# Within-chunk scores of a gated linear attention: computed transposed, chunk by chunk, instead of in pairs of chunks with a transpose

**Profiler page.** How to read it: one execution, slowest core, us unless ns; L and a number is a source line. 1 busy time by engine, 2 the same in 40 slices (tenths; PEclk the granted TensorE clock), 3 DMA queues, 4 the chain that set the end, 5 groups by cost and what they waited for, 6 DMA issues and landing times.

```text
span 1462.1 us, 26972 instructions
## 1 busy us (share of the span) xinstructions
PE 1176.5 (80%) x11325; PEld 749.6 (51%) x11325; DVE 501.1 (34%) x1162; ACT 342.7 (23%) x988; POOL 13.4 (1%) x21
## 2 busy tenths in 40 slices
PE   6999999798687767677689999997977776777674
PEld 5878885444343333333377888844433333333332
DVE  2463442453232322223235545325423232223222
ACT  1346730121111111111114467101211111111111
POOL 1000000000000000000010000000000000000000
PEclk9999999799898998989889999998999998999897
DMA  9723354599999999999963233565999999999993
GB/s 306 265 87 115 116 231 190 209 426 424 425 427 424 428 424 429 424 427 422 404 211 115 87 119 131 224 266 226 424 424 426 425 427 424 428 424 428 424 425 146
DMA packets 65460, 468.18 MB, mean 320 GB/s; under 512 B 5048, under 2 KB 7152, under 8 KB 32624
## 3 DMA queue, kind: packets, MB, share of 16 engines
q1 hardware_dynamic: 64192, 466.30, 78.0%
q0 software_dynamic: 464, 0.82, 0.3%
q10 hardware_dynamic: 736, 0.06, 0.0%
HBM read 466.11 MB, written 1.05 MB: 320 GB/s over the span
## 4 chain that ended last, share of the span: by engine, by line
PE 57%; DMA 16%; DVE 12%; issue 10%; ACT 4%; SPq 0%; ACTq 0%; DVEq 0%
PE score L656 16%; DMA late<-in_w_expert_up 16%; PE unit L459 12%; PE unit L456 7%; PE turn L678 6%; DVE yaT L1442 6%; PE out L610 2%; PE unit L610 2%; PE turn L670 2%; DVE ft L1444 1%; DVE yaT L1443 1%; ACT qT L996 1%; PE score L539 1%; PE score L594 1%; PE unit L582 1%
## 5 line engine op out<-in xcount | busy, mean ns | idle before, releaser
L656 PE MATMUL score<-ring,qT 128*32 128x256 f32 x2816 | 195.7, 438 | 118.2 <-issue 116.8
L656 PEld LDWEIGHTS score<-ring,qT 128*32 128x32 f32 x2816 | 113.5, 126 | 199.0 <-issue 167.0
L1441 DVE TENSOR_SCALAR yaT<-yaT 64x256 f32<-64x256 f32 x64 | 18.2, 285 | 556.1 <-ACT qT L996 556.1
L459 PE MATMUL unit<-hT,ring 128*128 128x256 f32 x896 | 199.0, 380 | 0.0
L459 PEld LDWEIGHTS unit<-hT,ring 128*128 128x128 f32 x896 | 168.2, 190 | 24.8 <-issue 3.0
L656 PE MATMUL score<-late,qT 128*32 128x256 f32 x1280 | 91.8, 447 | 52.3 <-issue 28.9
L640 PE MATMUL score<-xn,ft 128*32 128x256 f32 x1024 | 129.7, 637 | 0.0
L995 ACT ACTIVATE yaT<-score 64x256 f32<-64x256 f32 x64 | 24.1, 377 | 436.7 <-PE score L656 436.7
L1442 DVE RECIPROCAL yaT<-yaT 64x256 f32<-64x256 f32 x64 | 111.7, 1745 | 2.2
L456 PE MATMUL unit<-ring,hT 128*128 128x256 f32 x448 | 102.5, 390 | 1.9 <-DVE hT L1181 1.6
L656 PEld LDWEIGHTS score<-late,qT 128*32 128x32 f32 x1280 | 51.7, 127 | 91.6 <-issue 75.8
(11 more groups left out here) (216 smaller groups left out, 1241.0 us busy)
## 6 DMA issues: line engine op xcount, KB each, us to landing
ring<-in_w_expert_gate SPq DMA_DIRECT2D x44, 2048.0 KB, 33.9
ring<-in_w_expert_up SPq DMA_DIRECT2D x44, 2048.0 KB, 38.4
ring<-in_w_expert_down SPq DMA_DIRECT2D x44, 2048.0 KB, 37.1
ring<-in_w_in SPq DMA_DIRECT2D x20, 2048.0 KB, 19.5
late<-in_w_expert_gate SPq DMA_DIRECT2D x20, 2048.0 KB, 33.5
late<-in_w_expert_up SPq DMA_DIRECT2D x20, 2048.0 KB, 38.0
gate<-in_w_expert_down SPq DMA_DIRECT2D x20, 2048.0 KB, 36.7
ring<-in_w_out SPq DMA_DIRECT2D x4, 2048.0 KB, 7.8
```

Source lines behind the costliest of these rows:

```text
L459: m = pe.matmul(b[:, 256 * a:256 * a + 256], w[:, c, c0 + P * a:c0 + P * a + P], hT[:, c, :], start=(c == 0), stop=(c == KC - 1))
L656: m = pe.matmul(part(HB, b)[32 * q:32 * q + 32, :], hs[:, b, c % 2, c // 2, :], (wg, wu)[q // 2][:, c, 256 * (q % 2):256 * (q % 2) + 256], ...
```

**Old kernel.**

| | before |
|---|---|
| time, median of 3 runs (lowest to highest) | 1457.7 us (1455.53 to 1463.97) |
| the profiled execution's own time | 1463.97 us |
| its span | 1462.1 us |
| PE, PEld busy | 1176.5 us (80%), 749.6 us (51%) |
| DVE, ACT busy | 501.1 us (34%), 342.7 us (23%) |
| DMA moved | 468.18 MB, mean 320 GB/s |
| chain that ended last | PE 57%, DMA 16%, DVE 12%, issue 10%, ACT 4% |

**Reference program.**

```python
def _gla_chunkwise(q, k, v, logf):            # L = 256, DK = DV = 128, 4 heads, HGRN_CHUNK = 16
    ...
    b = jnp.cumsum(logf, axis=3)
    qe = q * jnp.exp(b)
    a = jnp.einsum('bhncd,bhnsd->bhncs', qe, k * jnp.exp(-b))
    a = jnp.where(tril, a, 0.0)
    o = jnp.einsum('bhncs,bhnse->bhnce', a, v)
    ...                                       # o gets qe @ state of the chunks before

o = direction(zf, lb[0], False) + direction(zb, lb[1], True)
```

**Modification.** The factors of the score product change places: the scaled keys become the weights (only the 32 to 128 of them that a chunk can reach, in steps of 32), the 16 queries of one chunk become the moving columns. The scores so arrive transposed, one 128x128 block for each direction. Where keys are left out, nothing is written, and the mask lies over it. VectorE masks each block with a triangle straight into `at_sb`, which has room for both; there is no addition, no transpose and no copy by ScalarE. `outputs` multiplies each of the two blocks with the values and adds up in PSUM, and now stands after the unit of its own step instead of before the unit of the next.

```diff
-            def at_turn(l, n):
-                wait(pe, "at_in", l, n + 1)
...
-                inc(pe.transpose(TB[1][:, 0:P], am4[:, 0, :], ident), "at_turned")

             def intra(l, n):
...
-                    for par in range(2):
-                        for j in range(4):
-                            m = pe.matmul(SB[n % 2][32 * j:32 * j + 32, P * (2 * r + par):P * (2 * r + par) + P],
-                                          qe[:, r, NT * h + T, 2 * j:2 * j + 2, :].rearrange("p c u -> p (c u)"),
-                                          ek[:, r, 2 * j + par, :], start=True, stop=True)
+                    for i in range(NCH):
+                        lo, hi = (0, 32 * (i // 2 + 1)) if r == 0 else ((0, 0, 64, 96)[i // 2], P)
+                        m = pe.matmul(SB[n % 2][lo:hi, P * r + CHUNK * i:P * r + CHUNK * i + CHUNK], ek[:, r, i, lo:hi],
+                                      qe[:, r, NT * h + T, i, :], start=True, stop=True)

             def outputs(l, n):
...
                 pe.matmul(o, at_sb[:, n % 2, 0, :], v, start=True, stop=False)
+                pe.matmul(o, at_sb[:, n % 2, 1, :], v, start=False, stop=False)

                 for n in range(8):
                     intra(l, n)
-                    if n >= 1:
-                        outputs(l, n - 1)
                     if n < 7:
                         unit(l, 14 + n)
                     else:
                         up_attn(l, 0)
-                    at_turn(l, n)
+                    outputs(l, n)
                     if n == 5:
                         y_turn(l, 0)
                 up_attn(l, 1)
-                outputs(l, 7)
                 up_attn(l, 2)

-            def at_out(l, n):
-                wait(act, "at_turned", l, n + 1)
-                if n >= 2:
-                    wait(act, "o_mm", l, n - 1)
-                inc(A(at_sb[:, n % 2, 0, :], TB[1][:, 0:P], ACT.Copy), "at_out")

             def at_in(l, n):
                 wait(dve, "at_mm", l, n + 1)
-                link(V.tensor_tensor(am4, SB[n % 2][:, :].rearrange("p (m s) -> p m s", m=4),
-                                     C("pairs").rearrange("p (m s) -> p m s", m=4), ALU.mult))
-                link(V.tensor_tensor(am4[:, 0:2, :], am4[:, 0:2, :], am4[:, 2:4, :], ALU.add))
-                inc(V.tensor_tensor(am4[:, 0, :], am4[:, 0, :], am4[:, 1, :], ALU.add), "at_in")
+                if n >= 2:
+                    wait(dve, "o_mm", l, n - 1)
+                for r, name in ((0, "tri_f"), (1, "tri_b")):
+                    m = V.tensor_tensor(at_sb[:, n % 2, r, :], SB[n % 2][:, P * r:P * r + P], C(name), ALU.mult)
+                inc(m, "at_in")
```

More of the change, by code:

```diff
@@ L64 @@
 for _name, _n in [("ident", P), ("before", P), ("ones", P), ("win0", P), ("win1", P), ("cos", NT * 32),
-                  ("sin", NT * 32), ("pairs", 4 * P), ("iota", SLOTS), ("limits", 7), ("falling", NE),
+                  ("sin", NT * 32), ("tri_f", P), ("tri_b", P), ("iota", SLOTS), ("limits", 7), ("falling", NE),
                   ("over_at", MAX_OVER)]:
@@ L112, in constants @@
         put(name, f(angle).astype(np.float32).reshape(NT, P, half).transpose(1, 0, 2).reshape(P, -1))
-    causal = np.stack([i[None, :] <= i[:, None], i[None, :] >= i[:, None]], 1)
-    own = np.stack([(i // CHUNK) % 2 == par for par in range(2)], 1)
-    put("pairs", causal[:, :, None, :] * own[:, None, :, None])
+    put("tri_f", i[:, None] <= i[None, :])
+    put("tri_b", i[:, None] >= i[None, :])
     put("iota", 1 + np.arange(SLOTS)[None])
@@ L169, in layers_program @@
         vv = late1[:, n_b + 1536:n_b + 1792].rearrange("p (t s) -> p t s", t=NT)
-        am4 = late1[:, n_b + 1024:n_b + 1536].rearrange("p (m s) -> p m s", m=4)
         def C(name):
@@ L272, in layers_program @@
         for n, per in (("turned", 8), ("unit_mm", UNITS), ("qk_turned", 3), ("score_mm", 4), ("prob_turned", 4),
-                       ("pv_mm", 4), ("kend_turned", 2), ("state_mm", 2), ("at_mm", 8), ("at_turned", 8), ("o_mm", 8),
+                       ("pv_mm", 4), ("kend_turned", 2), ("state_mm", 2), ("at_mm", 8), ("o_mm", 8),
                        ("y_turned", 2), ("ua_mm", 4), ("uh_mm", 4), ("wout0_mm", 2), ("wout_mm", WO_PARTS), ("logit_mm", 1), ("pos_mm", 1), ("count_mm", 1),
@@ L279, in layers_program @@
                        ("unit_seen", UNITS), ("sigmoid", 16), ("squares", 4), ("prob_exp", 4), ("f_log", 4), ("kend_exp", 1),
-                       ("kendT_in", 2), ("state_in", 2), ("ek_exp", 16), ("qe_exp", 2), ("qc_exp", 2), ("osq", 2), ("prob_out", 4), ("at_out", 8),
+                       ("kendT_in", 2), ("state_in", 2), ("ek_exp", 16), ("qe_exp", 2), ("qc_exp", 2), ("osq", 2), ("prob_out", 4),
                        ("gexp", 1), ("e2exp", 1), ("rows_in", NE), ("gu_seen", NE), ("hidT_in", NE), ("y_in", NE), ("selT_in", NE),
@@ L536, in intra, with outputs @@
                         wait(pe, "qe_in", l, r + 1)
-                    for par in range(2):
-                        for j in range(4):
-                            m = pe.matmul(SB[n % 2][32 * j:32 * j + 32, P * (2 * r + par):P * (2 * r + par) + P],
-                                          qe[:, r, NT * h + T, 2 * j:2 * j + 2, :].rearrange("p c u -> p (c u)"),
-                                          ek[:, r, 2 * j + par, :], start=True, stop=True)
+                    for i in range(NCH):
+                        lo, hi = (0, 32 * (i // 2 + 1)) if r == 0 else ((0, 0, 64, 96)[i // 2], P)
+                        m = pe.matmul(SB[n % 2][lo:hi, P * r + CHUNK * i:P * r + CHUNK * i + CHUNK], ek[:, r, i, lo:hi],
+                                      qe[:, r, NT * h + T, i, :], start=True, stop=True)
                 inc(m, "at_mm")
-            def at_turn(l, n):
+            def outputs(l, n):
+                T, h = n // HH, n % HH
                 wait(pe, "at_in", l, n + 1)
@@ L548, in at_turn @@
                     wait(pe, "state_in", l, 2)
-                else:
-                    wait(pe, "at_out", l, n)
-                inc(pe.transpose(TB[1][:, 0:P], am4[:, 0, :], ident), "at_turned")
[L553 to L556, removed]
                     wait(pe, "ya_in", l, 4)
@@ L1062, in _ @@
                         ek_exp(l, n + 1)
-                    at_out(l, n)
-                    if n < 7:
                         unit(l, 14 + n)
```

**Estimate beforehand.** The prediction took TensorE to bound the mixer steps: scores 2.35 - 1.01, value product + 0.22, transpose - 0.11 make +1.45 us a step, +23 us for sixteen, reaching the end whole: 1481 us, range 1469 to 1497.

**Outcome.** Slower: a run takes 2.7% more time than it did.

| | before | after |
|---|---|---|
| time, median (lowest to highest), same session | 1458.47 us (1455.53 to 1463.97) | 1498.97 us (1497.1 to 1501.28) |
| ratio, 95% interval | | 1.0267 (1.0245 to 1.0289) |
| span of the profiled execution | 1462.1 us | 1502.3 us |
| PE, PEld busy | 1176.5, 749.6 us | 1220.8, 791.1 us |
| DVE, ACT busy | 501.1, 342.7 us | 486.9, 341.3 us |

The change costs 40.5 us, and the two stretches grew by 19.45 + 21.02 = 40.5 us. Nothing of it was swallowed behind them, and nothing came on top: outside the stretches the two profiled executions took 1312.9 us before and 1312.6 us after.

What follows compares the result with a forecast made beforehand.

Steps and rivals of the forecast that it cites:

- TensorE alone bounds the stretch: Eight head-and-tile steps in each mixer layer: TensorE work is the whole chain of waits, 8.67 us a step.
- freed VectorE and ScalarE work is worth nothing: In the mixer steps, VectorE's two fewer operations and ScalarE's missing copy free engines that nobody waits for.
- the transpose and the extra value product cancel to +0.11 us: On TensorE, each step loses the transpose, 0.11 us, and gains one more product with the values, 0.22 us.
- a pass with few moving columns costs its weight load, 0.875 ns for a column: In the new scores, the weight load sets a pass's price, 0.875 ns a column, from passes of 36 moving columns.
- the scores at 2.35 us a step: Score products of each mixer step: 2,688 weight columns in 32 passes take 2.35 us, against 1.01 us now.
- one of two things that would lead to +37 us: In the scores, loads not hidden where tile width changes, or some 30 ns more per pass, bring the sum near +37 us.
- The way to the other side: Narrow score loads overlap, scores cost about the same, each step saves 0.1 to 0.2 us: 1455 us; chance of faster 0.04.

**Why the prediction was wrong.**

The prediction said 1481 us, +23, in a range of 1469 to 1497; the kernel took 1498.97 us, +40.5. That the kernel gets slower, and that TensorE sets its time there, was right; the size was not. **The main cause of the measured outcome is the form of the new score products: few moving columns under wide weights of changing width. Their weight loads take 2.91 us in each of 16 steps where the old scores took 1.01, which is 30.4 us, and they bring TensorE's clock down in five steps, another 8.3 us.** With the same products cut into weights of 32 columns, nothing else changed, the kernel took 1465.34 us, and of the 40.5 us by which the two stretches that hold the steps had grown 36.2 were gone.

- **That TensorE alone bounds the stretch, and that freed VectorE and ScalarE work is worth nothing: right.** From the first scores of a layer to the last value product the chain of waits is TensorE's alone in both kernels, with DMA busy for 0.50 of the time there before and 0.41 after. VectorE was busy for 14.2 us less and nothing came back for it. The stretches grew by 19.45 and 21.02 us, and the kernel by their sum.
- **That the transpose and the extra value product cancel to +0.11 us: right.** With them the wait of 0.2 us at the change from 32-wide to 128-wide weights moved from the first value product into the projection unit; all together measured +0.10 us.
- **That a pass with few moving columns costs its weight load, 0.875 ns for a column: right for tiles of one width.** The loads start 28 to 31, 55 to 59, 82 to 85 and 111 to 112 ns apart for 32, 64, 96 and 128 columns. With 128-wide weights everywhere, 16 and on average 72 moving columns gave the same 3.48 us of scores. The Trainium skill has the rule in "TensorE: Matmul & The Clock Gate", section LDWEIGHTS, columns divided by 1.2 in ns, so 107 ns for 128; the trace agrees nearly, with 111 to 112.
- **The term that was mis-sized: the scores at 2.35 us a step, measured 2.91.** The sum left the changes of width out, and named them only as one of two things that would lead to +37 us (the other, some 30 ns more for each of 32 passes, comes to +39). Each of the four inside a step's scores and the one behind them costs about 107 ns, 0.54 us in all and 9 us in sixteen steps. With 128-wide weights throughout, no load had such a wait, and 32 of them took 3.48 us. It was legible ahead of time that the new form changes its width, and the old trace had one such change to price it by, 0.42 us for a value product right behind the 32-wide scores against 0.22 us for the next.
- **The step that was missing: the clock.** The prediction has no term for it; the stretches ran at 2.4 GHz before. In the changed kernel it fell to 1.2 GHz five times, in or just behind the scores, at 1.57 to 1.69 us each. That the scores' 16 moving columns bring it about is shown, by one trace of each kernel: with all weights 128 wide there were eight drops and 1515.95 us; with the same loads and passes but more moving columns there was none, and 1500.77 us; with each step's scores in two halves, half a unit apart, there was none either, and 1487.54 us. These 8.3 us carried the time beyond the range: the steps at full clock make +32.2 us, 1491 us.
- **The way to the other side, that narrow loads overlap as the old scores' did: it named a real mechanism, and the wrong kernel for it.** The prediction's other way was that the new scores cost as much as the old and each step saves 0.1 to 0.2 us, 1455 us. 32-wide loads in different column groups do overlap: with all weights cut to 32 columns, the scores' 84 passes took 1.17 us. But the change made 24 of its 32 passes wider than 32 columns, and put the eight narrow ones in two runs of four, each run into one group; all of them went one after the other, the narrow ones 28 to 31 ns apart. The old scores were the ones that gained: 32-wide weights in four column groups, whose four products start 7 ns apart, the next four 0.11 us behind the first. And even with the overlap there was nothing to save, 1.17 against 1.01 us of scores, while the wait of 0.2 us had only moved: 1465.34 us.

Of 17.3 us by which the sum fell short, 9.0 are the term of the scores and 8.3 the clock.

Not tried: the changes of width alone, at unchanged weight columns and without the overlap of narrow weights. Their price is read from the gaps in the trace, and from their absence with one width.

**What to carry to other kernels.**

When the small operand moves to the moving side, a matmul's price becomes its weight load, as with 16 to 128 moving columns here: count weight columns, not products, and compare with what 32-wide weights in four column groups did at once before. If few columns must move, cut the weights into pieces of one width, 32 columns spread over the four groups, so that their loads overlap and the width doesn't change between them; here it turned 2.91 us into 1.17, which is still no gain on the 1.01 us of before. A row of passes with 16 moving columns also brought the clock down for the dense work behind it; with 3.6 us of dense work between its halves it did not. Look at the granted clock, and not at the busy share, which was full throughout.

**What the runs showed of the hardware that was not expected.**

- A change of the weights' width delays the next load by about 107 ns (32 to 64, 64 to 96, 128 to 64, 64 to 32, 32 to 128) and by 0.20 us from 128 to 32; 96 to 128 costs nothing, 85 ns from start to start.
- TensorE, busy without a gap, dropped from 2.4 to 1.2 GHz in or behind its passes with 16 moving columns, in 5 of 16 steps of the changed kernel and in 8 of 16 with 128-wide weights throughout; a drop adds 1.69 us to a unit of 7.10.
- 84 weight loads of 32 columns over four column groups, each with its matmul of 16 moving columns, ran in 1.17 us, 14 ns each; in one group they start 28 to 31 ns apart.
